# The second layer's feed-forward: first product as seven block products

**Profile.** How to read it: one execution, slowest core, us unless ns; L and a number is a source line. 1 busy time by engine, 2 the same in 40 slices (tenths; PEclk the granted TensorE clock), 3 DMA queues, 4 the chain that set the end, 5 groups by cost and what they waited for, 6 DMA issues and landing times. The chain is left out here.

```text
span 2428.1 us, 36937 instructions
## 1 busy us (share of the span) xinstructions
PE 2281.3 (94%) x11598; PEld 1900.3 (78%) x11598; DVE 1736.5 (72%) x2835; ACT 1100.7 (45%) x1985; POOL 1022.5 (42%) x816
## 2 busy tenths in 40 slices
PE   5989979999999999999699799888999999999998
PEld 3768868888888888888687677766778888888887
DVE  5653787777777777777774688871688787878776
ACT  5553443333333333333443588882343444444443
POOL 0003623433333443333656476765435353545443
PEclk9999999999999999999799899999999999999999
DMA  7434112222222222222212211104111111121212
GB/s 272 176 130 174 66 35 70 86 87 72 84 78 69 70 82 98 69 80 88 105 53 109 81 36 34 35 22 191 44 35 53 51 46 57 37 67 35 69 35 96
DMA packets 79297, 192.75 MB, mean 79 GB/s; under 512 B 6896, under 2 KB 15472, under 8 KB 75888
## 3 DMA queue, kind: packets, MB, share of 16 engines
q1 hardware_dynamic: 76288, 184.92, 22.4%
q10 hardware_dynamic: 2928, 6.82, 0.8%
HBM read 174.94 MB, written 16.78 MB: 79 GB/s over the span
## 5 line engine op out<-in xcount | busy, mean ns | idle before, releaser
L862 POOL TENSOR_TENSOR ht<-ht,l_side 128x512 f32<-128x512 f32 x224 | 301.3, 1345 | 919.2 <-ACT l_side L971 910.8
L1275 DVE SCALAR_TENSOR_TENSOR ht<-l_yy_ps,mod,ht 128x512 f32<-128x512 f32 x672 | 466.1, 743 | 26.9 <-PE l_yy_ps L1591 26.0
L51 PE MATMUL l_z_ps<-nh,l_w1h 128*128 128x512 f32 (+1 forms) x1280 | 474.2, 370 | 11.7 <-DVE nl L1215 6.3
L52 PE MATMUL l_z_ps<-nl,l_w1h 128*128 128x512 f32 (+1 forms) x1280 | 473.2, 370 | 0.0
L53 PE MATMUL l_z_ps<-nh,l_w1l 128*128 128x512 f32 (+1 forms) x1280 | 472.6, 369 | 0.0
L1589 PE MATMUL l_yy_ps<-l_ah,l_w2h 128*128 128x512 f32 x896 | 355.6, 397 | 9.8 <-DVE ht L1275 6.9
L1590 PE MATMUL l_yy_ps<-l_al,l_w2h 128*128 128x512 f32 x896 | 351.0, 392 | 0.0
L1591 PE MATMUL l_yy_ps<-l_ah,l_w2l 128*128 128x512 f32 x896 | 350.5, 391 | 0.0
L971 ACT ACTIVATE l_side<-l_yy_ps,mod 128x512 f32<-128x512 f32 x224 | 154.1, 688 | 335.2 <-PE l_yy_ps L1591 335.2
L51 PEld LDWEIGHTS l_z_ps<-nh,l_w1h 128*128 128x128 f32 x1280 | 242.4, 189 | 54.5 <-issue 7.6
L53 PEld LDWEIGHTS l_z_ps<-nh,l_w1l 128*128 128x128 f32 x1280 | 242.5, 189 | 40.7
(11 more groups left out here) (250 smaller groups left out, 4515.5 us busy)
## 6 DMA issues: line engine op xcount, KB each, us to landing
l_aw<-ada SPq DMA_DIRECT2D x128, 256.0 KB, 2.9
l_w1f<-w SPq DMA_DIRECT2D x64, 512.0 KB, 3.5
l_w2f<-w SPq DMA_DIRECT2D x64, 512.0 KB, 4.9
maw<-ada SPq DMA_DIRECT2D x24, 1024.0 KB, 5.3
queries<-qhl SPq DMA_DIRECT2D x16, 512.0 KB, 2.8
stage<-queries SPq DMA_DIRECT2D x32, 256.0 KB, 2.7
early<-fnet_w SPq DMA_DIRECT2D x11, 512.0 KB, 4.5
early<-wo SPq DMA_DIRECT2D x11, 512.0 KB, 3.5
```

The lines of the kernel that those rows point to most:

```text
L51: pe.matmul(out, lh, rh, start=first, stop=False)
L52: pe.matmul(out, lh, rl, start=False, stop=False)
L862: pool.tensor_tensor(h, h, side[(i - 1) % 2][:], ALU.add).then_inc(s_add, 1)
L1275: dve.scalar_tensor_tensor(out=h, in0=y_ps[m][:], scalar=mod[:, layer, G2, c, 0:1], in1=h, op0=ALU.mult, op1=ALU.add).then_inc(s_acc, 1)
```

**Old kernel.**

| what | value |
|---|---|
| measured, median of 3 runs | 2429.96 us (2429.19 to 2434.77) |
| span of the profiled execution | 2428.1 us |
| busy over the span: TensorE, VectorE, ScalarE, GpSimd | 2281.3, 1736.5, 1100.7, 1022.5 us |
| ScalarE, one rounding of a 128x512 weight block (line 945) | 621 ns |
| ScalarE, one ReLU out of PSUM (line 953), from 1860 to 2340 us | 588 ns |
| GpSimd, one add to the residual stream (line 862), from 1860 to 2340 us | 1394 ns |
| TensorE's waits in the tail, from 1680 to 2428 us, longest | 3.2 us, for the norm's low part (line 1215) |

**Reference program.**

```python
def _sq_relu_mlp(h, w1, w2):
    return jnp.square(jax.nn.relu(h @ w1)) @ w2
...
        h_lat = h_lat + g1 * y_lat
        h_lat = h_lat + g2 * _sq_relu_mlp(_modulate(_rms_norm(h_lat, norm2_g[i]), sh2, sc2), mlp_w1[i], mlp_w2[i])
```

**Modification.** In layer 1 `strassen_tail` takes the place of `layer_tail`. The first product becomes seven block products as well, of 4 x 3 matmuls each: the halves of the norm's output (B11, B12 the first 512 channels of the two token blocks, B21, B22 the others) give the token sums T1 to T4 once, behind the norm, and the first weights' four blocks give four sums per pair. These sums, and the low parts of all seven first weights' blocks, are formed by GpSimd. The seven results meet in three PSUM banks; three of them are copied out by ScalarE and added to a later one by VectorE. The second product keeps its seven products in another order; three of its weights' low parts stay on GpSimd.

```diff
--- before.py
+++ after.py
@@ -147,7 +147,7 @@
             norm_qkv(nc, sem, sb, 1, park, mod, meanw, eps, ident, wqkv, qkg, rope, sink, nh, nl, sqs, ht, qd, kh, kl, hole, vs, nsink, stage, qhl, early, s_q, qb, s_qb)
             attention(nc, sem, sb, banks, masks, nsink, ident, qd, kh, kl, vs, nh, nl, hole_at, qb, s_q, s_qb, early, wo, s_pw)
         ht = sb("ht1", [P, KC, LAT])
-        layer_tail(nc, sem, sb, banks, 1, wo, early, s_pw, w1, w2, mod, meanw, eps, ident, nh, nl, ht, park=park, out=out)
+        strassen_tail(nc, sem, sb, banks, wo, early, s_pw, w1, w2, mod, meanw, eps, ident, nh, nl, nl_at, ht, park, out)
 
 
...
+def strassen_tail(nc, sem, sb, banks, wp, early, s_pw, w1, w2, mod, meanw, eps, ident, nh, nl, nl_at, ht, park, out):
...
+    HK = KC // 2
+    UNITS = 2 * KC
+    LATE = KC
+    NORMS_BY = {LATE + 3: 2, LATE + 4: 4, LATE + 5: 6, LATE + 6: 8}
+    Z_ORDER = ["M1", "M2", "M5", "M6", "M3", "M7", "M4"]
+    Z_BANK = {"M1": 0, "M6": 0, "M7": 0, "M4": 0, "M2": 1, "M5": 2, "M3": 2}
+    W1_ORDER = ["A11", "A12", "S1", "S2", "S4", "S3", "A22"]
+    TOK_OF = {"M1": "B11", "M2": "B21", "M5": "T1", "M6": "T2", "M3": "B22", "M7": "T3", "M4": "T4"}
+    Y_ORDER = ["M1", "M6", "M7", "M4", "M5", "M3", "M2"]
+    W2_ORDER = ["A11", "S2", "S3", "A22", "S1", "S4", "A12"]
+    ON_DVE2, ON_POOL2 = W2_ORDER[:4], W2_ORDER[4:]
+    A_ORDER = ["B11", "T2", "T3", "T1", "T4", "B22", "B21"]
...
+            @block.gpsimd
...
+                def low1(p, i):
+                    pool.wait_ge(s_w1h, w1_at(p, i))
+                    e = i % 3
+                    lo_part(pool, w1l[:, e].rearrange("p k n -> p (k n)"), w1f[:, W1_PLACE[W1_ORDER[i]]], w1h[:, e].rearrange("p k n -> p (k n)")).then_inc(s_w1l, 1)
+                def sum1(p, name, a, op, b, after):
+                    pool.wait_ge(s_w1s, p * 4 + (PRE + W1_SUM[name] - 1))
+                    if after is not None:
+                        pool.wait_ge(s_w1l, w1_at(p, W1_ORDER.index(after)))
+                    pool.tensor_tensor(w1f[:, W1_PLACE[name]], w1f[:, W1_PLACE[a]], w1f[:, W1_PLACE[b]], op).then_inc(s_w1s, 1)
+                def low2(p, name):
+                    i = W2_ORDER.index(name)
+                    pool.wait_ge(s_w2h, p * 7 + (PRE + i + 1))
+                    lo_part(pool, w2l[:, i % 3], w2f[:, W2_PLACE[name]], w2h[:, i % 3]).then_inc(s_w2p, 1)
+                def add(p, i):
+                    _, h = chunk(i, SIDE)
+                    pool.wait_ge(s_ya, p * 7 + (PRE + i + 1))
+                    pool.wait_ge(s_add, p * 7 + (PRE + i))
+                    pool.tensor_tensor(h, h, side[i % 2][:], ALU.add).then_inc(s_add, 1)
+                def first1(p):
+                    low1(p, 0)
+                    sum1(p, "S3", "A11", ALU.subtract, "A21", "A11")
+                    low1(p, 1)
+                    sum1(p, "S1", "A21", ALU.add, "A22", None)
+                def second1(p):
+                    low1(p, 2)
+                    sum1(p, "S2", "A22", ALU.subtract, "S3", "S1")
+                    sum1(p, "S4", "A12", ALU.subtract, "S2", "A12")
+                def outputs(p, more):
+                    add(p, 0)
+                    if more:
+                        first1(p + 1)
+                    add(p, 1)
+                    if more:
+                        second1(p + 1)
+                    low2(p, "S1")
+                    add(p, 2)
+                    low2(p, "S4")
+                    add(p, 3)
+                    low2(p, "A12")
+                    for i in (4, 5, 6):
+                        add(p, i)
+                def pair(p, more):
+                    for i in (3, 4, 5, 6):
+                        low1(p, i)
+                    outputs(p, more)
...
+                def first_difference(j):
+                    d = t_full("T1", j)
+                    pool.wait_ge(s_tsum["T3"], j + 1)
+                    pool.tensor_tensor(d, d, t_full("T2", j), ALU.subtract).then_inc(s_tsum["T1"], 1)
+                def low_t(t, j):
+                    hi, lo = t_parts(t, j)
+                    pool.wait_ge(s_thi[t], j + 1)
+                    if t == "T3":
+                        pool.wait_ge(s_tsum["T2"], j + 1)
+                    lo_part(pool, lo, t_full(t, j), hi).then_inc(s_tlo[t], 1)
+                low_p(1)
+                for u in range(UNITS):
+                    if u + 2 < UNITS:
+                        low_p(u + 2)
+                    if u:
+                        squares(u - 1)
+                    if u == LATE + 2:
+                        first1(0)
+                    if u == LATE + 5:
+                        second1(0)
+                squares(UNITS - 1)
+                low1(0, 3)
+                low1(0, 4)
+                for j in range(HK):
+                    first_difference(j)
+                    low_t("T1", j)
+                    if j:
+                        low_t("T3", j - 1)
+                low_t("T3", HK - 1)
+                low1(0, 5)
+                low1(0, 6)
+                outputs(0, True)
+                with pool.Fori(1, PAIRS - 1) as p:
+                    pair(p, True)
+                pair(PAIRS - 1, False)
+            @block.scalar
...
+                def high1(p, i):
+                    name = W1_ORDER[i]
+                    if name in W1_SUM:
+                        act.wait_ge(s_w1s, p * 4 + (PRE + W1_SUM[name]))
+                    else:
+                        act.wait_ge(s_w1, p * 16 + 16)
+                    if i >= 3:
+                        act.wait_ge(s_z, z_at(p, Z_ORDER[i - 3]))
+                    act.activation(w1h[:, i % 3].rearrange("p k n -> p (k n)"), w1f[:, W1_PLACE[name]], ACT.Copy).then_inc(s_w1h, 1)
+                def high2(p, name):
+                    i = W2_ORDER.index(name)
+                    if name in W2_SUM:
+                        act.wait_ge(s_w2s, p * 4 + (PRE + W2_SUM[name]))
+                    else:
+                        act.wait_ge(s_w2, p * 32 + 32)
+                    if i >= 3:
+                        act.wait_ge(s_y, y_at(p, i - 3, 3))
+                    act.activation(w2h[:, i % 3], w2f[:, W2_PLACE[name]], ACT.Copy).then_inc(s_w2h, 1)
...
+                def pair_end(p, more):
+                    act.wait_ge(s_z, z_at(p, "M4"))
+                    act.activation(slot[SLOT["B21"]][:], z_ps[0][:], ACT.Relu).then_inc(s_rl, 1)
+                    if more:
+                        high1(p + 1, 0)
+                        high1(p + 1, 1)
+                    high(p, "T4")
+                    side_read(p, 1)
+                    high2(p, "S1")
+                    high(p, "B22")
+                    if more:
+                        high1(p + 1, 2)
+                    side_read(p, 2)
+                    high2(p, "S4")
+                    high(p, "B21")
+                    side_read(p, 3)
+                    high2(p, "A12")
...
+            @block.vector
...
+                def third_sum(j):
+                    d = t_full("T3", j)
+                    dve.wait_ge(s_tn, KC + 2 * j + 2)
+                    dve.wait_ge(s_nl, KC + j + 1)
+                    dve.scalar_tensor_tensor(out=d, in0=d, scalar=dsh[:, j:j + 1], in1=plain(1, j), op0=ALU.add, op1=ALU.subtract).then_inc(s_tsum["T3"], 1)
+                def second_sum(j):
+                    d = t_full("T2", j)
+                    dve.wait_ge(s_tsum["T1"], j + 1)
+                    dve.wait_ge(s_tsum["T3"], j + 1)
+                    dve.scalar_tensor_tensor(out=d, in0=d, scalar=shift2(j), in1=t_full("T3", j), op0=ALU.add, op1=ALU.add).then_inc(s_tsum["T2"], 1)
+                def fourth_sum(j):
+                    d = t_full("T4", j)
+                    dve.wait_ge(s_tsum["T2"], j + 1)
+                    dve.wait_ge(s_nl, KC)
+                    dve.scalar_tensor_tensor(out=d, in0=d, scalar=shift2(HK + j), in1=wide(t_full("T2", j)), op0=ALU.add, op1=ALU.subtract).then_inc(s_tsum["T4"], 1)
...
+                def pair_start(p):
+                    weights_start(p)
+                    zsum(p, "B11", "M2", 1)
+                    low(p, "B11")
+                    weights_more(p)
+                def pair_rest(p):
+                    zsum(p, "B12", "M3", 2)
+                    diff(p, "T1", "B12", "B11")
+                    zsum(p, "B22", "M7", 3)
+                    square(p, "B22")
+                    diff(p, "T2", "B22", "T1")
+                    diff(p, "T3", "B22", "B12")
+                    acc(p, 0, 0)
+                    low(p, "T2")
+                    acc(p, 0, 1)
+                    low(p, "T3")
+                    acc(p, 0, 2)
+                    low(p, "T1")
+                    low2(p, "A22")
+                    square(p, "B21")
+                    diff(p, "T4", "B21", "T2")
+                    acc(p, 1, 0)
+                    low(p, "T4")
+                    acc(p, 1, 1)
+                    acc(p, 1, 2)
+                    acc(p, 2, 0)
+                    low(p, "B22")
```

(82 more changed lines are left out.)

485 lines of the change are left out of this document (added).

**After the run.** The edit cost 4.6% of the run time.

The changed kernel takes 2544.28 us (2543.61 to 2545.8) against 2432.0 for the kernel before: a ratio of 1.0463, 95% interval [1.0448, 1.0478]. The profiled execution spans 2541.7 us, 113.6 more than the 2428.1 before.

What follows compares the result with a forecast made beforehand. TensorE sets the time, delayed by GpSimd's chain: 15 x (6.9 - 2.7) = +63 us, the last pair -3, the start +17, together +77 us on the kernel before, giving 2507 us, range 2460 to 2545.

Steps and rivals of the forecast that it cites:

- main step: In each pair TensorE waits about 6.9 us for GpSimd's in-order passes ending with S1's low part, before the fifth block product.
- the start: Around the first pair, blocks three to six wait for token sums: 27 us of waiting, 17 more than the 10 now.
- The saving: On TensorE, 12 matmuls fewer per pair take 2.7 us off the path, 43.6 us over 16 pairs.
- GpSimd's price: GpSimd makes 21 passes of 512 columns per pair, each 1.30 us alone and 1.74 when meeting VectorE.
- the last pair: The pair at the kernel's end was to get 3 us shorter.
- VectorE's lateness: A VectorE pass between two SBUF tiles is held, 1.40 us for 0.69, leaving its queue little slack.

**Why the prediction was right in its direction and only half right in its main step.**

**The main cause.** The change takes 2.7 us of matmuls out of each pair and gives GpSimd 11 passes of 512 columns on first weights, where it had two of 1024. They lengthen two paths that lead to the fifth block product of the second product and end there almost together. One is the chain of GpSimd's passes itself; its last, the low part of the weight block S1, ended 0.10 us before that product began. The other is VectorE's queue: GpSimd's passes hold VectorE's passes between SBUF tiles, VectorE comes late with the updates that free TensorE's banks, and TensorE waits, 4.1 us at once in most pairs, and runs at about half clock behind it (0.53 over 3.6 us in one pair). With those 11 passes cut to 16 of 512 columns, in all pairs but the first, and nothing reordered, the kernel took 2488.32 us instead of 2544.28; with three of them only moved behind the low part of S1, it took 2535.81. So most of the gain lies beyond GpSimd's chain, with VectorE. By spans, of the 113.6 us lost 55.3 went with these passes; 32.6 stayed in the start and the first pair, and 25.7 in the other 15 pairs, where TensorE still waits 1.7 us for VectorE.

**Right: slower, and the price of single passes.** The range of 2460 to 2545 us held the measured 2544.28 only by its width, at its very edge; the likeliest value, 2507, was 37 us short. The saving was sized well: 12 matmuls at 0.227 us, 2.7 us per pair. So was GpSimd's price, 1.30 us alone and up to 1.7 beside VectorE. What was missed all points one way: 19 us in 14 pairs that grew by 5.6 us each, not 4.2, 15 in the start and 1.6 in the last pair.

**Half right: what TensorE waits for.** The prediction let TensorE lose 6.9 us per pair to GpSimd, which had nine passes to make before the low part of S1. In one pair in the middle that low part was done at 2200.59 (2199.29 + 1.30), and the fifth block product began at 2200.69, 15.2 us after the second, where 36 matmuls need 8.2. So the chain is about as long as computed, and the 7.0 us lost are nearly those of the forecast. But TensorE lost only 0.21 us of them at the fifth block product: it had been stopped before, two products earlier, for 4.1 us by VectorE, and slowed by the clock. With the moved passes out of the chain's way, all work kept, the low part of S1 was done 4 to 5 us before the fifth block product and the kernel was only 8.5 us faster. The prediction priced one path and left a second of the same length without a term. A chain that is as long as computed need not be the only one that ends there.

**Wrong: what VectorE's lateness costs.** The prediction saw a VectorE pass held for 1.40 us instead of 0.69 and said only that the queue had little slack. It had none. In the stretch of pairs from 1840 to 2400 us the low parts of the second weights went from 687 ns before the change to 1218, those of the hidden blocks from 894 to 1132. The Trainium skill, "SBUF — State Buffer", section "SBUF: two separate sides", says that the port pair which GpSimd shares with VectorE is an exclusive lock for a whole instruction, taken by VectorE's operations with two SBUF inputs, and that the loser fully blocks. The trace agrees: updates that read PSUM and SBUF stayed at 743 and 744 ns, while the low parts, with two SBUF inputs, got longer, single ones by up to the rest of a GpSimd pass. The sums of second weights did not get longer, 945 ns for 1018: before the change one of the four in a pair already met a GpSimd pass of 1024 columns and took 2.08 us. Changing VectorE's order alone gave nothing (2545.17 us), as GpSimd's chain then ended 0.10 us before the fifth block product in all 15 pairs before the last. With GpSimd's order changed as well the kernel took 2534.85 us, within 1 us of the run with GpSimd's order alone: the held passes are all needed within a few products. With the chain out of the way and three of VectorE's passes cut to 16 columns it took 2509.46.

**Left out: the clock.** No term stood for it. Behind the 4.1 us wait the granted clock was 0.53 for 3.6 us in one pair, and 0.50 from 2239.2 to 2244.1 us in the next; over the pairs it was 0.94. A matmul cost 0.249 us instead of 0.227, 3.7 us per pair. At 1.00, in the last pair, it still cost 0.236, so the clock's share is, as an estimate, 168 x (0.249 - 0.236) = 2.2 us per pair, half of the 4.6 us of waiting itself.

**Mis-sized: the start.** The prediction gave 17 us to the start and 4.2 net to the first pair, 21 in all; measured were 36.6. From the second block of the first product to the fifth TensorE waited 36 us, not 27, in rounds of 9.88 us in which VectorE, GpSimd and ScalarE wait for each other in turn, and the granted clock from 1757 to 1830 us was 0.66. The prediction's bounds of 22 to 38 us held the wait; its middle was too hopeful, as it added up passes and not the handing on.

**Last pair: minus 3 forecast, minus 1.4 measured.** GpSimd's passes for a next pair are missing there; TensorE's wait is 1.54 us instead of 4.1, and the pair takes 54.17 us for 55.59 before. The 14 pairs before it are 46.5 - 40.9 = 5.6 us longer each, 78 in all. So where these passes are missing the change gains, within one execution. With the passes cut short in all pairs but the first, the 14 pairs still took 42.8 us each, 1.9 more than before.

**Still open.** How the 55.3 us divide between held passes and half clock was not separated. A shorter queue on VectorE with GpSimd's chain left as it is was not tried; by the 0.10 us at the fifth block product it should gain little. Another order of the rounds at the start was not tried either.

**What to carry to other kernels.**

An engine that is half idle is not free: GpSimd was busy for 47% of the pairs' time before the change and 63% after it, and VectorE's passes between SBUF tiles paid for it, 4.5 us of VectorE time per pair. When work moves there, count the VectorE passes with two SBUF inputs that fall into the same microseconds, and give each the rest of a GpSimd pass; then follow VectorE's queue to the first thing that TensorE waits for. When one chain has been priced, look for a second that ends near it: changing either alone gave 8.5 us or nothing here. A saving of 7% of the matmuls, 2.7 us per pair, was worth less in this kernel than one wait of 4.1 us and the clock behind it.

**What the hardware showed that had not been expected.**

- Short passes are held too: VectorE's pass of 16 columns took 0.17 us free and 0.85 held, GpSimd's 0.22 free and 0.66 beside VectorE.
- The same waits do not always give the same clock. In the last pair of the changed kernel waits of 1.54 and 0.41 us left it at 1.00; in the last pair of the run with GpSimd's short passes, waits of 1.54 and 0.41 us were followed by 0.50 from 2459.1 to 2462.4 us, and that pair took 55.71 us, not 54.17, with the same number of instructions on each engine:

```profile
2430.71:2486.42 55.71, 48.72 (x233) 39.12 (x231) 35.43 (x50) 26.24 (x46) 15.34 (x15) 0.97 0.21 76
```
